# The tail of a causal convolution: last channel group gated inside its neighbour's taps, channel norm by token tiles, two loads and two stores put off

## What was changed

The last two groups give one more round of taps each to PE. Group 7's pointwise product comes ahead of group 6's taps on PE; its gate and its diagonals (in a buffer of their own, `DL`, over a dead part of `HC`) come after the tenth tap of group 6 on DVE, its history on ACT ahead of group 6's strip copies. Group 6's fold goes to bank 1, and its addition after the fourth tap of group 7. The norm's mean is kept in two banks, one for the first token tile and one for the others. Subtraction, squares, variance and root run for the first tile alone and then, with the projection of the first tile under way, for the other two; squares are summed over channels in four column strips at once (`squares_summed`), copied out by ACT and spread by one matmul (`variance`). The Silu of tiles 1 and 2 is awaited chunk by chunk. SP's two loads after the pointwise products and POOL's two stores wait for the last taps (`taps_done`). The diff, cut; its parts follow the engines in the order SP, POOL, PE, ACT, DVE:

```diff
-ROUNDS = (3, 3, 2, 3, 2, 3, 3, 4)
+ROUNDS = (3, 3, 2, 3, 2, 3, 4, 5)
+GATED_AFTER, FOLDED_AFTER = 9, 3
+FIRST_TILE, OTHER_TILES = slice(0, P), slice(P, TOK)
...
+        DL = YS[:, 0:2, :].rearrange("p k n -> p (k n)")[:, 0:PE_TAPS[-1] * STRIP].rearrange("p (w n) -> p w n", n=STRIP)
+        VS = FO[:, 0, :]
...
+        def diagonal(c):
+            return DL if c == KD - 1 else DG[:, c % 2, 0:PE_TAPS[c], :]
+        def folded_in(c):
+            return PS[:, 1 if c == KD - 2 else 4, 0:TOK]
...
             sp.wait_ge(S("glu_done"), KD)
+            sp.wait_ge(S("taps_done"), KD)
             for q in FIRST[1][8:10]:
...
             pool.wait_ge(S("uhist_ready"), KD)
+            pool.wait_ge(S("taps_done"), KD)
             store(o["conv_prompt"], U[:, :, PBLK - 1, LS:LS + HIST])
...
                 for u in range(2 * h, 2 * h + 2):
+                    if between and u % 2:
+                        between()
...
-                        if parts and u == 0 and (t == 0 or k == 0):
-                            pe.wait_ge(S(parts), KD * (t + 1) if t else k + 1)
+                        if parts and u == 0:
+                            pe.wait_ge(S(parts), KD * t + k + 1)
...
                 if c == KD - 1:
-                    pe.wait_ge(S("y_conv"), c)
+                    pe.wait_ge(S("strips_out"), c)
...
                 fold(c)
-                if c == KD - 3:
-                    taps(c + 1)
                 glu_half(c + 2, 1)
-            fold(KD - 2)
+            taps(KD - 2)
             def mean(c):
                 pe.wait_ge(S("y_conv"), c + 1)
-                last = mm(PS[:, 2, 0:TOK], C["onesd"], YC[:, c, :], start=c == 0, stop=c == KD - 1)
-                if c == KD - 1:
-                    last.then_inc(S("mean_done"), 1)
+                for bank, cols in ((2, FIRST_TILE), (3, OTHER_TILES)):
+                    last = mm(PS[:, bank, 0:cols.stop - cols.start], C["onesd"], YC[:, c, cols], start=c == 0,
+                              stop=c == KD - 1)
+                    if c == KD - 1:
+                        last.then_inc(S("norm_summed"), 1)
+            def squares_summed(bank, cols, parts):
+                for k in range(KD):
+                    if k % 4 == 0:
+                        pe.wait_ge(S("ysq_ready"), parts + k // 4 + 1)
+                    j = k % NSTRIP
+                    last = mm(PS[STRIP * j:STRIP * (j + 1), bank, 0:cols.stop - cols.start], C["ones"][:, 0:STRIP], YS[:, k, cols],
+                              start=k < NSTRIP, stop=k >= KD - NSTRIP, skip_group_check=True, tile_position=(0, STRIP * j))
+                last.then_inc(S("norm_summed"), 1)
+            def variance(bank, cols, n):
+                pe.wait_ge(S("norm_read"), 2 * n - 1)
+                mm(PS[:, bank, 0:cols.stop - cols.start], C["onesd"], VS[:, cols], start=True, stop=True,
+                   skip_group_check=True).then_inc(S("norm_summed"), 1)
             pe.wait_ge(S("u_ready"), KD - 1)
             for c in range(3):
                 mean(c)
+            pe.wait_ge(S("u_ready"), KD)
+            fold(KD - 2)
             taps(KD - 1)
-            for c in range(3, KD - 1):
+            for c in range(3, KD - 2):
                 mean(c)
             fold(KD - 1)
-            filler(0, 2, cst, TOK)
+            mean(KD - 2)
+            filler(0, 1, cst, TOK)
             mean(KD - 1)
-            filler(0, 1, cst, TOK)
-            for c in range(KD):
-                pe.wait_ge(S("ysq_ready"), c + 1)
-                last = mm(PS[:, 3, 0:TOK], C["onesd"], YS[:, c, :], start=c == 0, stop=c == KD - 1)
-            last.then_inc(S("mean_done"), 1)
-            filler(0, 4, cst, TOK)
+            filler(6, 1, cst, TOK)
+            squares_summed(0, FIRST_TILE, 0)
+            variance(1, FIRST_TILE, 1)
+            filler(6, 3, cst, TOK)
             def conv_projected(t, h):
-                out_half("c", 8, YC, 1, t, h, "z_ready")
+                if t == 0 and h == 0:
+                    out_half("c", 8, YC, 1, t, h, "z_ready")
+                    squares_summed(5, OTHER_TILES, 2)
+                elif t == 0:
+                    out_half("c", 8, YC, 1, t, h, "z_ready", lambda: variance(4, OTHER_TILES, 2))
+                else:
+                    out_half("c", 8, YC, 1, t, h, "z_ready")
...
+            history(0)
+            for c in range(KD):
+                if c + 1 < KD:
                     sigmoids(c + 1)
+                if c == KD - 2:
+                    history(c + 1)
                 act.wait_ge(S("taps_done"), c + 1)
...
+                if c + 2 < KD:
+                    history(c + 1)
...
+            squared(FIRST_TILE, 0)
+            sums_copied(0, FIRST_TILE, 1)
+            deviation(1, FIRST_TILE, 1)
             preload(ACT.Silu)
             for t in range(NT):
+                if t == 1:
+                    squared(OTHER_TILES, 2)
+                    sums_copied(5, OTHER_TILES, 2)
+                    preload(ACT.Sqrt)
+                    deviation(4, OTHER_TILES, 2)
+                    preload(ACT.Silu)
...
-                gated(c)
                 if c + 1 < KD:
+                    gated(c)
+                if c + 2 < KD:
                     diagonals(c + 1)
-                else:
-                    folded(c - 1)
...
+                    if c == KD - 2 and n == GATED_AFTER:
+                        gated(KD - 1)
+                        dve.wait_ge(S("glu_done"), KD)
+                        diagonals(KD - 1)
+                    if c == KD - 1 and n == FOLDED_AFTER:
+                        folded(c - 1)
...
+            centred(2, FIRST_TILE, slice(0, 4))
+            centred(2, FIRST_TILE, slice(4, KD))
+            for k in (0, 2, 4):
+                centred(3, OTHER_TILES, slice(k, k + 2))
             q.settle()
             for t in range(NT):
                 cols = slice(P * t, P * (t + 1))
+                if t == 1:
+                    centred(3, OTHER_TILES, slice(6, KD))
+                    q.settle()
-                dve.wait_ge(S("cstd_ready"), 1 + min(t, 1))
+                dve.wait_ge(S("norm_read"), 2 + 2 * min(t, 1))
```

More of the change, by code:

```diff
@@ L955, in ret_projected, with out_half @@
                 last.then_inc(S("ret_done"), 1)
-            def out_half(seg, first, lhs, lay, t, h, parts=None):
+            def out_half(seg, first, lhs, lay, t, h, parts=None, between=None):
                 i = 2 * t + h
@@ L1284, in taps @@
                             w = NSTRIP * m + j
-                            last = mm(PS[STRIP * j:STRIP * (j + 1), 4 + i, 0:TOK], DG[rows, c % 2, w, :],
+                            last = mm(PS[STRIP * j:STRIP * (j + 1), 4 + i, 0:TOK], diagonal(c)[rows, w, :],
                                       U[rows, c, :, w:w + LS], start=m == 0, stop=m == ROUNDS[c] - 1,
@@ L1294, in fold @@
                 for i in range(NSTRIP):
-                    last = mm(PS[STRIP * i:STRIP * (i + 1), 4, 0:TOK], C["strip"], RS[:, c % 2, i, :], start=True,
+                    last = mm(folded_in(c)[STRIP * i:STRIP * (i + 1), :], C["strip"], RS[:, c % 2, i, :], start=True,
                               stop=True, skip_group_check=True, tile_position=(0, STRIP * i))
@@ L1588, in _, with history @@
             sigmoids(0)
-            for c in range(KD):
+            def history(c):
                 act.wait_ge(S("u_ready"), c + 1)
@@ L1613, in _, with squared, sums_copied, deviation @@
                     q.do(A(FO[:, c % 2, :], PS[:, 4, 0:TOK], ACT.Copy), S("fold_out"))
+                if c + 2 < KD:
+                    history(c + 1)
             preload(ACT.Sqrt)
[L1615 to L1619, removed]
-                q.do(A(VR[:, cols], PS[:, 3, cols], ACT.Sqrt, bias=C["eps"]), S("cstd_ready"))
+            def squared(cols, n):
+                for i in range(2):
+                    act.wait_ge(S("yc_centred"), n + (i + 1) * (1 if cols is FIRST_TILE else 2))
+                    q.do(A(YS[:, 4 * i:4 * i + 4, cols], YC[:, 4 * i:4 * i + 4, cols], ACT.Square), S("ysq_ready"))
+            def sums_copied(bank, cols, n):
+                act.wait_ge(S("norm_summed"), 2 * n + 1)
+                q.do(A(VS[:, cols], PS[:, bank, 0:cols.stop - cols.start], ACT.Copy), S("norm_read"))
+            def deviation(bank, cols, n):
+                act.wait_ge(S("norm_summed"), 2 * n + 2)
+                q.do(A(VR[:, cols], PS[:, bank, 0:cols.stop - cols.start], ACT.Sqrt, scale=1.0 / STRIP, bias=C["eps"]),
+                     S("norm_read"))
+            squared(FIRST_TILE, 0)
+            sums_copied(0, FIRST_TILE, 1)
+            deviation(1, FIRST_TILE, 1)
             preload(ACT.Silu)
             for t in range(NT):
+                if t == 1:
[4 more added lines that the diff above has]
+                    preload(ACT.Silu)
                 cols = slice(P * t, P * (t + 1))
@@ L2102, in folded @@
                     dve.wait_ge(S("fold_done"), c + 1)
-                    part = PS[:, 4, 0:TOK]
+                    part = folded_in(c)
```

(18 more changed lines are left out.)

9 lines of the change are left out of this document (3 added, 6 removed).

## The program it belongs to

```python
def conv_glu(h, w_pw1, b_pw1):
    a, g = jnp.split(jnp.einsum('btd,dc->btc', h, w_pw1) + b_pw1, 2, axis=-1)
    return a * jax.nn.sigmoid(g)

def conv_rest(u_ext, w_dw, b_dw, ln_g, ln_b, w_pw2):
    y = lax.conv_general_dilated(u_ext, w_dw[:, None, :], window_strides=(1,), padding='VALID',
                                 dimension_numbers=('NWC', 'WIO', 'NWC'),
                                 feature_group_count=CONV_CH) + b_dw
    y = jax.nn.silu(layer_norm(y, ln_g, ln_b))
    return jnp.einsum('btc,cd->btd', y, w_pw2)
```

## Where the time went without the edit

| | us |
|---|---|
| three runs, median (lowest to highest) | 909.61 (908.74 to 910.03) |
| the profiled execution | 910.24 |
| its span | 908.4 |
| PE / DVE / ACT busy in the span | 857.8 / 339.2 / 214.0 |

### Profiler output for the unedited kernel

One profiled execution on the slowest core, in us unless ns is written; L12 is line 12 of the kernel. 1 busy time (PEld: TensorE's weight loads), 2 busy tenths in 40 slices (PEclk: granted clock), 3 DMA queues, 4 the chain that ended last, 5 costly groups with the idle time before them and its releaser, 6 DMA issues.

```text
span 908.4 us, 14196 instructions
## 1 busy us (share of the span) xinstructions
PE 857.8 (94%) x5434; PEld 499.3 (55%) x5434; DVE 339.2 (37%) x818; ACT 214.0 (24%) x466; POOL 93.4 (10%) x110
## 2 busy tenths in 40 slices
PE   8999999999999999899788999989999999989875
PEld 5888888888943333333237555448973333333222
DVE  1521653533541221222145789983262221222115
ACT  4322323522311111111123222335121111111110
POOL 1310000000011111111100000000011111111110
PEclk9999999999999999999999999999999999999998
DMA  9971830495979999999999622043559999999996
GB/s 355 416 287 53 207 113 19 166 414 217 381 292 419 413 417 418 417 419 418 417 408 420 279 93 92 3 122 148 203 189 399 419 404 420 416 418 419 418 420 245
DMA packets 49730, 276.91 MB, mean 305 GB/s; under 512 B 11304, under 2 KB 11456, under 8 KB 20920
## 3 DMA queue, kind: packets, MB, share of 16 engines
q1 hardware_dynamic: 35472, 244.94, 66.6%
q0 software_dynamic: 13616, 30.02, 9.5%
q10 hardware_dynamic: 576, 1.05, 0.3%
HBM read 267.62 MB, written 31.66 MB: 329 GB/s over the span
## 4 chain that ended last, share of the span: by engine, by line
PE 66%; DMA 11%; SPq 10%; DVE 7%; issue 2%; ACT 2%; DVEq 0%; ACTq 0%; POOLq 0%
PE PS L716 13%; PE PS L1146 13%; SPq L473 10%; PE PS L1170 8%; PE PS L1266 8%; DMA slot<-in_experts 7%; PE PS L976 7%; PE PS L953 2%; DMA slot<-outs 2%; PE PS L1124 2%; DVE X L1638 2%; DMA outs<-Y,IDX 2%; PE PS L1285 2%; PE PS L1081 1%; PE PS L1254 1%
## 5 line engine op out<-in xcount | busy, mean ns | idle before, releaser
L1146 PE MATMUL PS<-slot,XG 128*64 128x512 f32 x1024 | 229.9, 596 | 14.1 <-DMA slot<-in_experts 13.6
L1146 PEld LDWEIGHTS PS<-slot,XG 128*64 128x64 f32 x1024 | 70.6, 137 | 152.5 <-issue 134.2
L1969 DVE SCALAR_TENSOR_TENSOR hid_by_token<-PS,SC,SG 128x256 f32<-128x256 f32 x32 | 15.5, 484 | 335.0 <-ACT SG L1532 335.0
L716 PE MATMUL PS<-slot,HT 128*128 128x256 f32 x576 | 131.2, 382 | 1.4 <-ACT HT L1372 1.4
L1170 PE MATMUL PS<-slot,HID 128*64 128x512 f32 x512 | 117.1, 599 | 7.0 <-ACT HID L1537 7.0
L716 PEld LDWEIGHTS PS<-slot,HT 128*128 128x128 f32 x576 | 107.1, 190 | 19.3 <-ACT HT L1372 3.5
L1266 PE MATMUL PS<-HC,slot 128*128 128x384 f32 x224 | 75.6, 492 | 0.0
L1170 PEld LDWEIGHTS PS<-slot,HID 128*64 128x64 f32 x512 | 34.1, 138 | 64.7 <-issue 58.6
L1546 ACT ACTIVATE Y<-PS,SC 128x1024 f32<-128x1024 f32 x32 | 35.7, 1114 | 143.8 <-PE PS L1170 143.8
L1532 ACT ACTIVATE SG<-PS,SC 128x256 f32<-128x256 f32 x32 | 15.2, 475 | 215.2 <-PE PS L1146 215.2
L634 POOL DMA_INDIRECT XGT<-rows,IDX x34 | 34.8, 1023 | 302.8 <-DVE SC L1962 249.1
(11 more groups left out here) (310 smaller groups left out, 849.4 us busy)
## 6 DMA issues: line engine op xcount, KB each, us to landing
slot<-in_experts SPq DMA_DIRECT2D x192, 1024.0 KB, 16.2
slot<-in_w_pw SPq DMA_DIRECT2D x12, 1024.0 KB, 12.6
slot<-in_w_in SPq DMA_DIRECT2D x11, 1024.0 KB, 11.8
outs<-slot POOLq DMA_DIRECT2D x12, 512.0 KB, 10.3
slot<-outs SPq DMA_DIRECT2D x6, 1024.0 KB, 9.0
slot<-in_w_out SPq DMA_DIRECT2D x4, 1024.0 KB, 7.6
rows<-X POOLq DMA_DIRECT2D x6, 512.0 KB, 8.8
KTC<-in_k_past POOLq DMA_DIRECT2D x1, 2048.0 KB, 13.8
```

The source lines that it names most:

```text
L716: last = mm(PS[:, in_bank(n), 0:UCOL], HT[:, k, P * t:P * (t + 1)], w[:, k, :], start=k == 0, stop=k == KD - 1)
L1146: last = mm(PS[CAP * e:CAP * (e + 1), 2 + p % 2, :], XG[:, p % 2, k, CAP * e:CAP * (e + 1)], w[:, k % 2, e, :], start=k == 0, stop=k == KD ...
```

## Timing with the edit

New time over old: 0.9957, so close to no change.

| | before | after |
|---|---|---|
| median of 8 runs each, us (lowest to highest) | 909.94 (908.74 to 910.95) | 906.76 (904.81 to 907.59) |
| the profiled execution / its span | 910.24 / 908.4 | 907.59 / 905.8 |

The ratio is 0.9957, with a 95% interval of 0.9944 to 0.997: faster by 2.7 to 5.1 us. The forecast was 904.8; the median lies 2.0 above it and within the range.

The account below looks back on a forecast made before the run. The chain was taken to run through DVE's taps, the norm, PE's projection and router, then the streaming experts. 3.2 + 3.3 - 1.7 = 4.8 us off the median of 909.61 gave 904.8, range 902.8 to 907.0.

Parts of the forecast that it names:

- Part 1: Convolution's end on DVE: eight taps go to PE, gate moves inside group 6's taps; DVE alone ends at 602.7, not 606.7.
- each us beyond it costs one us: Group 7's gate on DVE waits for the sigmoid: cover 0.4 us, each us of wait beyond it costs one us.
- Part 2: Convolution's end on PE and ACT, 0.7 later than DVE alone; first subtraction near 604.6 against 607.76: 3.2 us gained.
- Part 3: Norm of the first token tile: 6.3 us instead of 9.66 to the first projection, 3.3 us gained (1.7 to 4.9).
- Part 4: PE's full stream: strip sums, a variance matmul and a late tile 1 added, 1.7 us lost (0.9 to 3).
- Part 5: SP's two loads and POOL's two stores, put off to the last taps: cost zero.
- The clock in the norm: Rival: narrow matmuls with waits in the new norm make PE's clock fall; 906.5 us, chance 0.12.
- the six loads: Rival: six loads start with the last Silu, 6 us later, and hold up the experts; 915.7 us, chance 0.07.
- the router's clock: Rival: the fall of PE's clock in the router, 1.7 us of work, goes away; 903.1 us, chance 0.08.
- The table switches: Rival: ACT's table switches cost more than the profile row shows, 1.1 us each; 906 us, chance 0.04.
- The tiles bring nothing: Rival: in the norm, new hand-overs and the late tile 1 eat the 3.3 us gain; 908.1 us, chance 0.09.

Follow-up runs that it names:

- The early gate: The changed kernel with group 7's gate behind two taps of group 6 on DVE instead of nine: 906.2 us.
- the tighter kernel: The changed kernel with one filler ahead of the last mean dropped and the other tiles' variance matmul issued three matmuls earlier: 904.63 us, ratio 0.9926.
- the norm-only run: The kernel before with only the new norm by token tiles; convolution, loads and stores as before: 908.26 us, ratio 0.9974.
- the repeat: The changed kernel run again without any edit, for a second profile: 906.83 us, ratio 0.9951.

## Review

### Why the prediction came out as it did

**Part 1, DVE.** Predicted: gate reached at 589.9, sigmoid done at 589.5, group 7 at 595.2, all in before's time. Measured, lined up: 589.87, 589.40 (590.52 + 0.58 - 1.70) and 595.11. But "each us beyond it costs one us" failed: the same part 2 had PE and ACT end the stage 0.7 after DVE, and that lead is cover as well. The early gate showed some 1.8 us of it.

**Part 2, PE and ACT end the convolution.** This is what happened: the last addition waits 1.46 for the fold. The size was off: the last mean at 604.44 lined up instead of 604.1, the subtraction at 604.93 instead of 604.6, a gain of 2.83 for 3.2. Most of that is fold 7, which the sum had start at 602.0 with the end of the copies; it started at 602.25 (603.95 - 1.70). The filler ahead of the last mean stood in the sum with 0.67 and took a step of 0.65. Removing it, in the tighter kernel, brought the first projection forward by half a us, so it was on the path as the sum had it.

**Part 3, the first tile's norm.** From subtraction to first projection 6.23 us for the 6.3 predicted, against 9.66 before: 3.43 gained for 3.3. The Trainium skill's rule of part 4 (ScalarE: Activation LUTs, What ACT_TABLE_LOAD costs), a drain behind the table load, can be read here too. The timeline of ACT, after:

```profile
610.42 1.28 ACT L1395 ACT_TABLE_LOAD   x1
611.72 0.20 ACT L1395 ACTIVATE stat<-cst 128x1 f32<-128x1 f32 x1
612.23 3.18 ACT L1694 ACTIVATE YC<-YC,small 128x128 f32<-128x128 f32 x8 [0.30 <-DVE YC L2230]
```

The load ends at 611.70, the next function starts at 611.72, and the first Silu waits for DVE: no drain, so the measurement decides against that part of the rule here, and the load is hidden.

**Part 4, PE's added work.** 1.99 us for 1.7, all of it the norm's by the norm-only run. Strip sums have a step of 1.00 (619.94 to 620.94), the variance 0.43, as reckoned. The late second tile costs 0.33, for 0.3: the 24 matmuls from 624.93 take 10.73 to the next line at 635.66, and at the step of the kernel before (48 in 20.80, from 617.42 to 638.22) they would take 10.40. The remaining 0.24 lies in the first tile's matmuls around the strip sums, and the sum had no term for it. Moving the variance forward won 0.38 back.

**Part 5, loads and stores.** The waits cost nothing, as said: with either one left out the time is the same. The step's reading of them failed: it asked only who waits for these transfers, and not what the transfers hold up while they run. With the convolution's new order they hold up PE's instructions, and the waits are worth 2.4 us in the median.

**The sum.** 2.83 + 3.43 - 1.99 = 4.27 for 4.8. The 0.5 is mostly the late start of fold 7 (0.25) and the matmuls around the strip sums (0.24); what the tighter kernel wins lies outside the sum, apart from the second tile's 0.3. Of the 2.0 us between the median and the forecast another 0.3 is the kernel before, 909.94 here and 909.61 in the forecast. For the other 1.1 no step of the sum accounts: the medians gain 3.18 here and 3.94 in the repeat, the trace 4.27. The clock of the routers comes and goes by as much (1.56 of the 1.70 by which the profiles were lined up are layer 0's router, 5.40 for 3.84), but that it is the cause here isn't shown. The median lies nearer to two rivals' times (906.5 and 906) than to the forecast, and only the traces rule these out.

**The rivals.** The clock in the norm, the six loads and the router's clock were all real mechanisms that this change didn't set off: the first is held off by the fillers, the second by some 10 us of empty DMA time, the third is still there in layer 1 (5.46). The prediction counted 21 us of empty time from 640 to 680; that was the kernel before, and after the change this stretch has a share of 0.69, so 12, not far above the 11 at which it saw the danger begin (columns as in rows 1):

```profile
640.00:680.00 40.00, 38.74 (x262) 33.58 (x261) 18.67 (x76) 8.13 (x17) 3.09 (x4) 0.96 0.69 259
```

The table switches cost nothing beyond the row (part 3). "The tiles bring nothing" is refuted by the norm-only run.

### What to carry to other kernels

Ask of a bulk transfer not only who waits for it but what shares its DMA engines: an engine in a dense run of short instructions needs its next block of instructions on time, and a wait that moves the transfers behind that run can be worth more than the work it orders. A stage that two engines end almost together gives each of them a cover as large as its lead, so a wait on the other one is priced from there. When two profiled executions are compared, line them up at the last point that the change can't have touched.

### What the runs showed of the hardware

- TensorE can run out of instructions. Behind stores, or loads and stores, a block of 16 KB over the instruction queue started 2 to 4 us late (15.2 and 17.7 us behind the fold instead of 13.2); the taps stopped for 0.7 to 2.59 us at the block's border, and went on 2.4 to 2.6 us after the packet's start. The profile names no releaser for it ("issue").
- After the 2.59 us stop the granted clock was 0.50 (1.2 instead of 2.4 GHz) in the stretch 605 to 608, from some 0.9 us after PE went on, and the means took 3.90 instead of 2.23; stops of 0.7 and 1.17 left it at 1.00. Without fillers, a norm in which PE was mostly idle brought it down to 0.50 too (607 to 610).
- The clock in the router's narrow matmuls falls in about half of these executions, for some 1.5 us each. What decides it isn't shown.
